# The first norm of a two-layer trunk: asking for, squaring and summing the second half of x earlier, with two blocks of constants later

### What does this kernel compute?

```python
mod = silu(c) @ w_ada[l] + b_ada[l]           # shift and scale are its first columns
h = _rms_norm(x, g_norm1) * (1.0 + sc1) + sh1
proj = h @ w_in
a, uv, p, r = jnp.split(proj, [2*GROUP_W, 4*GROUP_W, 5*GROUP_W], axis=-1)
qf, kf, qb, kb, v, g = jnp.split(r, 6, axis=-1)   # rotated heads
s = einsum('hpq,bnqhd->bnphd', ws, vh) + b        # the gate, which reads the late constants
```

### What was edited?

- The second half of x is asked for when the third modulation chunk is finished (mod_done) and not when the fourth chunk's weights have landed.
- ScalarE squares kt 0 to 3 in front of the copy of unit 0, kt 4 to 7 in front of that of unit 1. VectorE adds the pairs behind its products of units 0 and 1.
- TensorE sums in unit 2 and not in unit 4; Ln and Exp move along. Scales and shifts of layer 0 take the places of layer 1 (from unit 3 on).
- The 640 KB of spbf are asked for behind the chunk gu and not behind rq; TensorE waits for them ahead of the first gate's matmuls and no longer ahead of the first key transpose (which reads only the identity, loaded at the start).
- gb_tab (256 KB) is taken out of the tables' load and asked for by SyncE when state step 1 of layer 0 is done; VectorE waits for it ahead of the first gate's addition.

```diff
-STATS_AT = (4, 1)
-SCALE_DVE = ({5: 1, 6: 4, 7: 7}, {3: 1, 4: 4, 5: 7})
+STATS_AT = (2, 1)
+SCALE_DVE = {3: 1, 4: 4, 5: 7}
-SHIFT_AT = ({5: (0, 1, 2), 6: (3, 4, 5), 7: (6, 7)}, {3: (0, 1), 4: (2, 3), 5: (4, 5), 6: (6, 7)})
+SHIFT_AT = {3: (0, 1), 4: (2, 3), 5: (4, 5), 6: (6, 7)}
...
         def pe_key_transpose(e, l, h):
             if h == 0:
                 e.wait_ge(*qk_copied(l, 15))
-                e.wait_ge(sb_in.sem, sb_in.at())
...
         def pe_gate(e, l, ti, half):
+            if (l, ti, half) == (0, 0, 0):
+                e.wait_ge(sb_in.sem, sb_in.at())
...
         def act_heads(e, l):
+                if l == 0 and u < 2:
+                    for kt in range(4 * u, 4 * u + 4):
+                        act_sq(e, 0, 0, 1, kt)
                 e.wait_ge(rope_done.sem, rope_done.at(l, u))
...
-                if l == 0 and u in (1, 2):
-                    for kt in range(4 * u - 4, 4 * u):
-                        act_sq(e, 0, 0, 1, kt)
...
         def dve_heads(e, l):
-                if l == 0 and u in (2, 3):
-                    dve_pairs(e, 0, 0, 1, 4 * u - 8, 4 * u - 6)
+                if l == 0 and u < 2:
+                    dve_pairs(e, 0, 0, 1, 4 * u, 4 * u + 2)
...
         def dve_gate(e, l, ti, half):
+            if (l, ti, half) == (0, 0, 0):
+                e.wait_ge(gb_in.sem, gb_in.at())
...
         def gpsimd(e):
-                elif chunks[i] == ('rq', 0):
+                elif chunks[i] == ('gu', 0):
                     e.dma_start(out=sb[:, 0:rope_cols], in_=d_bf[:, 0:rope_cols]).then_inc(sb_in.mark(), 16)
...
         def sync(e):
-            e.wait_ge(*w_here(('ada', 0, FIRST_MODS[3])))
+            e.wait_ge(mod_done.sem, mod_done.at(0, FIRST_MODS[2]))
...
-            e.dma_start(out=sp[:, small_cols:NS], in_=d_sp[:, small_cols:NS]).then_inc(tab_in.mark(), 16)
+            e.dma_start(out=sp[:, tab_cols:NS], in_=d_sp[:, tab_cols:NS]).then_inc(tab_in.mark(), 16)
...
                 for i in (1, 3, 5, 7):
                     e.wait_ge(*step_done(l, i))
+                    if (l, i) == (0, 1):
+                        e.dma_start(out=sp[:, small_cols:tab_cols], in_=d_sp[:, small_cols:tab_cols]).then_inc(gb_in.mark(), 16)
```

More of the change, by code:

```diff
@@ L372, in _emit @@
         tab_in = Sig(prog, "tab_in", 16)
+        gb_in = Sig(prog, "gb_in", 16)
         sb_in = Sig(prog, "sb_in", 16)
@@ L875, in act_heads @@
                     act_rs(e, l, 0, 1)
-                for kt in SHIFT_AT[l].get(u, ()):
+                for kt in SHIFT_AT.get(u, ()):
                     act_shift(e, l, 0, 1, kt)
+                if l == 0 and u < 2:
+                    for kt in range(4 * u, 4 * u + 4):
+                        act_sq(e, 0, 0, 1, kt)
                 e.wait_ge(rope_done.sem, rope_done.at(l, u))
@@ L1188, in dve_heads @@
                 e.tensor_tensor(out=pst[:], in0=pst[:], in1=cosT[:, HS[half]], op=ALU.mult).then_inc(qk_rot.mark(l, u), 1)
-                if l == 0 and u in (2, 3):
-                    dve_pairs(e, 0, 0, 1, 4 * u - 8, 4 * u - 6)
-                if u in SCALE_DVE[l]:
-                    dve_scale(e, l, 0, 1, SCALE_DVE[l][u])
+                if l == 0 and u < 2:
+                    dve_pairs(e, 0, 0, 1, 4 * u, 4 * u + 2)
+                if u in SCALE_DVE:
+                    dve_scale(e, l, 0, 1, SCALE_DVE[u])
                 if u == 14:
@@ L1549, in sync @@
             small_cols = SP32_OFF['gb_tab'][0]
+            tab_cols = SP32_OFF['diffT'][0]
             e.dma_start(out=sp[:, 0:small_cols], in_=d_sp[:, 0:small_cols]).then_inc(sp_in.mark(), 16)
```

### What did one profiled run look like?

The page is one execution under the profiler, slowest core; times in us unless marked ns, Lnnn a source line. Parts: engine busy times, 40 slices in busy tenths (PEclk is TensorE's granted clock), DMA queues, the critical chain, the costliest instruction groups (busy, mean ns, idle before and its releaser), DMA issues.

```text
span 820.1 us, 13422 instructions; the slowest of 8 cores (818.3 to 820.1 us)
## 1 busy us (share of the span) xinstructions
PE 751.6 (92%) x4722; PEld 349.6 (43%) x4800; DVE 390.7 (48%) x637; ACT 313.2 (38%) x531; POOL 128.7 (16%) x162
## 2 busy tenths in 40 slices
PE   0378999999999999999999999999999999999994
PEld 0133445444444444444444454544444444444441
DVE  3346465767554646521337465767653222211244
ACT  2255454968611111131225336787921111111211
POOL 1214431201010101011124070300100000001100
PEclk9999999999999999999999999999999999999997
DMA  9999991797999999469999983492984646259994
GB/s 180 165 215 181 164 168 48 109 165 129 143 144 151 152 154 153 71 79 154 152 143 140 157 143 75 56 152 45 148 132 62 95 61 88 36 74 145 154 177 149
DMA packets 33310, 104.73 MB, mean 128 GB/s; under 512 B 2272, under 2 KB 3040, under 8 KB 32736
## 3 DMA queue, kind: packets, MB, share of 16 engines
q0 software_dynamic: 28928, 92.22, 75.8%
q1 hardware_dynamic: 4320, 11.67, 4.7%
HBM read 190.84 MB, written 5.24 MB: 239 GB/s over the span
## 4 chain that ended last, share of the span: by engine, by line
PE 80%; DMA 6%; DVE 5%; issue 5%; ACT 4%; DVEq 0%; POOL 0%; ACTq 0%; POOLq 0%
PE ps L483 47%; PE ps L792 18%; PE ps L761 4%; PE ps L536 3%; DMA wring<-w_rq 3%; DMA wring<-w_ada 3%; PE ps L613 2%; DVE ntmp L1149 1%; DVE xT_sb L1378 1%; PE ps L472 1%; PE ps L489 1%; PE ps L596 1%; PE ps L636 1%; DVE xT_sb L1155 1%; DVE ntmp L1278 0%
## 5 line engine op out<-in xcount | busy, mean ns | idle before, releaser
L483 PE MATMUL ps<-hT,wring 128*128 128x512 bf16 x1936 | 440.4, 381 | 12.3 <-ACT hT L851 3.1
L483 PEld LDWEIGHTS ps<-hT,wring 128*128 128x128 bf16 x1984 | 192.1, 98 | 246.5 <-issue 23.4
L792 PE MATMUL ps<-arena,wring 128*128 128x512 bf16 x690 | 152.1, 379 | 0.8
L1387 DVE TENSOR_TENSOR arena<-ps,arena 128x512 bf16<-128x512 f32 x88 | 60.8, 691 | 170.5 <-PE ps L483 166.2
L1058 ACT ACTIVATE arena<-ps 128x512 f32<-128x512 f32 x88 | 52.6, 597 | 223.8 <-PE ps L483 223.7
L1378 DVE SCALAR_TENSOR_TENSOR xT_sb<-ps,mod,xT_sb 128x512 f32<-128x512 f32 x64 | 48.0, 750 | 130.0 <-PE ps L792 110.1
L792 PEld LDWEIGHTS ps<-arena,wring 128*128 128x128 bf16 x704 | 68.7, 98 | 83.5 <-issue 0.9
L831 ACT ACTIVATE sqb<-xT_sb 128x512 bf16<-128x512 f32 x80 | 46.6, 621 | 126.0 <-DVE xT_sb L1378 110.6
L761 PE MATMUL ps<-yTm,wring 128*128 128x512 bf16 x250 | 57.0, 379 | 1.2 <-DVE yTm L1310 0.8
L1125 DVE CUSTOM_DVE_ANT_0 yTm<-yTm,arena,sp_sb 128x1024 bf16<-128x1024 bf16 x44 | 54.6, 1277 | 0.0
L1483 POOL DMA_DIRECT2D wring<-w_ffo x32 | 22.8, 714 | 190.0 <-PE ps L792 98.8
(11 more groups left out here) (150 smaller groups left out, 568.1 us busy)
## 6 DMA issues: line engine op xcount, KB each, us to landing
wring<-w_ffi POOLq DMA_DIRECT2D x22, 1024.0 KB, 12.2
wring<-w_ffo POOLq DMA_DIRECT2D x32, 704.0 KB, 9.4
yTm<-w_ada POOLq DMA_DIRECT2D x15, 1024.0 KB, 13.0
wring<-w_ada POOLq DMA_DIRECT2D x6, 1024.0 KB, 21.7
wring<-w_dg POOLq DMA_DIRECT2D x4, 1088.0 KB, 20.5
xT_sb<-xT SPq DMA_DIRECT2D x4, 1024.0 KB, 13.4
wring<-w_wo POOLq DMA_DIRECT2D x4, 1024.0 KB, 17.9
yT<-xT_sb SPq DMA_DIRECT2D x16, 256.0 KB, 6.0
```

The costliest lines, as they stand in the source:

```text
L483: ins = e.matmul(pst[:], lhsT=wv_kt(kt), rhs=hT[:, kt, HS[half]], start=(kt == 0), stop=(kt == 7))
L792: ins = e.matmul(pst[:], lhsT=wv[:, j, :], rhs=act[:, j, HS[half]], start=(j == 0), stop=(j == 21))
L1387: e.tensor_tensor(out=act[:, j, HS[half]], in0=big.of('Up', l, j, half)[:], in1=sgt[:, n % 2, :], op=ALU.mult).then_inc(big.by_dve.mark('U ...
```

### How fast was the old version?

| | us |
|---|---|
| median of 3 runs (821.8 to 902.21) | 822.38 |
| the profiled execution | 823.34 |
| its span on the slowest core (6) | 820.1 |
| spans of the 8 cores | 818.3 to 820.1 |
| mean granted TensorE clock of the cores | 0.982 to 0.996 |

### What was expected?

TensorE bounds the kernel behind some 80 us, and the head before it waits for data. Sum 4.4 us sooner, plus 0.9, less 1.8 for the clock: 3.5 off 822.38, so 818.9 us, range 816.8 to 821.5.

### Faster or slower?

The edit hardly moved the run time (-0.28%).

Twenty executions each gave medians of 823.43 us before and 821.31 us after: ratio 0.9972, 95% interval 0.9965 to 0.9979, that is some 2.3 us faster. Two more measurements of the same kernel, each beside the kernel before on one chip, gave ratios of 0.9968 (0.9954 to 0.9983) and 0.9969 (0.9957 to 0.9981). A few slow executions, 19 us or more longer and with a lower granted clock on the cores that took longer (three of the forty here, up to 948.39 us), count in the medians and are left out of the ratios and means. The profiled execution took 819.76 us, its slowest core spans 817.9 us. Rows of after are of that core 2; lines past 370 stand one to five further down than before.

A forecast was written before the change was run, and what follows sets the result against it.

The forecast's parts named there:

- x's request and landing: Head of the kernel: SyncE asks for x's second half 3.87 us sooner, its last part lands near 52.1 us.
- Key heads: Units 0 to 2: key weights displaced by x land later, second near 47 us, at no cost before the sum.
- The last squares begin when x lands: ScalarE's last four squares start at x's landing, 52.1 us, and take 2.19 us.
- The sum 4.4 us sooner: TensorE's sum of the second half's squares ends at 55.3 us against 59.66, all 4.4 us reaching unit 9.
- The clock: TensorE at half speed: one stretch in units 3 and 4 costs 1.8 us, unit 9 at full speed returns 0.9 us.
- The norm chain: Exp, scales and shifts between sum and unit 8: last shift 11.3 us behind the sum, its matmul due at 11.4.
- Together behind the sum: From the sum on: 11.6 us to unit 8's end as now, then 0.9 us gained and 1.8 lost by clock.
- Constants: Later spbf and gb_tab: w_ada 4 lands near 77.6 us, reader near 80, covered by 2 us; effect within 0.3 us.
- A: Rival, full clock: no half-speed stretch behind the new wait; 5.3 us gained, 817.1 us; chance 0.22.
- B: Rival: x lands little sooner, sum 2 us sooner, half-speed stretch; 1.5 us gained, 820.9 us; chance 0.16.
- C: Rival: w_ada 4 lands no sooner and TensorE meets it, gain cut at 1.4 us, 821.0 us; chance 0.08.
- D: Rival, slower: sum ends at 59.7 us, units 3 and 4 at half speed; 2.5 us lost, 824.9 us; chance 0.05.

The follow-up runs named there:

- sum_late: Changed kernel with squares, pairs, sum, scales and shifts of x's second half back at their old units, early request and late constants kept: 824.32 us, 1.0038 to before.
- sq_first: Changed kernel with all eight squares of the second half ahead of the copy of unit 0: 820.22 us, 0.9962 to the kernel before.
- const_early: Changed kernel with both blocks of constants asked for at their places of before: 821.26 us, 0.9996 to the kernel before.
- x_late: Changed kernel with the request for x's second half back at its place of before: 822.81 us, 1.002 to the kernel before.
- scale_order: Changed kernel, layer 0's scales reordered: VectorE does 1 in unit 4, 4 and 7 in unit 6; GpSimd 6 before 5: 821.7 us, 0.9971 to before.
- both: Changed kernel with all eight squares ahead of unit 0's copy and layer 0's scales reordered on VectorE and GpSimd: 820.45 us, 0.9963 to the kernel before.
- pool7: Changed kernel with layer 0's scales 0 to 6 on GpSimd and only 7 on VectorE, in unit 6: 821.27 us, 0.9971 to the kernel before.

### Why was the prediction right or wrong, point by point?

The time came out inside the range, 2.4 us above the number; the range held by its width, for several steps below did not. 1.05 us of that is the base: it was set on the 822.38 shown, where twenty executions gave 823.43. The rest is the gain, forecast as 3.5 us and measured as 2.1 between the medians.

- *x's request and landing.* Right. Forecast: the request 3.87 us sooner, x landed at 52.1. Measured: the request 4.4 us sooner in the mean, x landed at 51.9 on core 2. The key heads paid for it packet for packet, as said, but more than forecast (next point).
- *Key heads: the price on the path is nothing, unit 2 is done by about 53.* This step failed. The delay of the first key head had no term, and the second, put near 47, was waited for until 48.2 to 50.2 on five cores. Unit 0 began 3.0 us later in the mean; unit 2 ended at 55.8 on core 2 and 54.8 in the mean (eight starts at 52.6 and durations of 1.89 to 2.91 us). sum_late shows that price alone, 1.5 us or more at the sum; it sets the sum on cores 0 and 6 of the first profile and on every core of sq_first.
- *The last squares begin when x lands.* This failed too: squares 4 to 7 stand behind the copy of unit 0, and that behind TensorE's rotation. The prediction followed the copies held up by squares, not the squares held up by a copy. sq_first shows 1.7 us of it, of which 0.5 at most reaches the sum.
- *The sum 4.4 us sooner.* So mis-sized: 3.0 us. Unit 9 then starts 1.3 us sooner in the mean (69.6 for 70.9), not 2.6 to 4.4.
- *The clock: one half-speed stretch behind the sum, 1.8 us; 0.9 us back at unit 9.* The second held in its mechanism: unit 9 runs at full speed on all eight cores. Its size was too large: by its own rows it is 2.62 - 1.89 = 0.7 us, and before only four of eight cores had a slow unit 9, 0.6 us in the mean. The first fell: behind the sum no core shows a slow unit, and the way to the reader is 25.04 to 25.07 us on all. The slow stretches lie in front of the sum, in units 0 to 2, where they are part of the shortfall above.
- *The norm chain isn't in the way, 0.1 us of cover; if VectorE is 1 us later, 1 us comes back.* The condition came true, by another path. The prediction gave VectorE's scales no price of their own, though the trace behind the earlier trace rows had them long already, next to GpSimd:

```profile
62.77 1.56 DVE L1149 SCALAR_TENSOR_TENSOR ntmp<-xT_sb,modA,rs_n 128x512 f32<-128x512 f32 x1
...
65.45 1.78 DVE L1149 SCALAR_TENSOR_TENSOR ntmp<-xT_sb,modA,rs_n 128x512 f32<-128x512 f32 x1
```

There TensorE waited 0.25 to 0.42 us for VectorE. After the change it is 1.1 us on every core, not at unit 8 for hT, as the step had it, but at the rotations of two units before it.
- *Together behind the sum.* The forecast had 0.9 us lost from there on, measured 0.8 (25.06 for 24.28), by another route. Of 3.9 us for two more units, 2.27 us of waits for hT are gone, 1.6 us of half speed and load waits too, and 0.8 us of VectorE are new. The agreement of the two sums proves nothing.
- *Constants.* Right in its sizes: w_ada 4 at 77.6 as forecast, no reader waits, nothing late behind. Too mild in its weight: named as cover, it decides over all of the gain in the time (0.9997 without it).
- *Rivals.* A fell with the sum. B has the nearest time (1.5 us) and 2 us at the sum for 3.0 measured, but not its cause. C is near to what const_early made of the kernel, though C kept 1.4 us and const_early shows no gain clear of noise. D's mechanism, half speed behind the sum after a long stand, is x_late. None of the three signs named for a wrong forecast came (x after 54, key weights holding unit 2 or 3 beyond 55.3, unit 8 waiting for hT), and yet the sum was 1.4 us short: the signs were too coarse for the step that failed.

### What carries over to other kernels?

When work is moved ahead in one engine's order, ask both ways: what does it hold up, and what now stands ahead of it; the second is easily missed, and an operation's duration must be taken from a row with the same neighbours. Where a queue is full, an early request is paid by the loads beside it, and bringing the compute forward pays only if the next load comes forward as well: a deferral that measures as nothing alone can carry the whole gain. Differences of half a microsecond in one stretch are better read from that stretch on eight cores, or from the mean of the cores' spans, than from the time of the slowest, and only between runs of one chip. A gap is a cost only if the work around it takes longer as a whole.

### What did the runs show of the hardware?

- A VectorE scalar_tensor_tensor over 8 columns took 1.09 and 1.34 us beside GpSimd's tensor_tensor and 0.21 us alone; over 512 columns 1.62 and 1.78 us, and 0.73 alone. GpSimd's took 1.42 us each beside the full ones, 1.24 beside the short ones and 1.23 in pool7.
- The unit behind a stand of 2.52 us ran at half speed on core 3 of scale_order (3.48 us) and at full speed, granted clock 1.00, on core 6; behind 1.97 us it ran at half speed on core 2 of both (3.57 us) and at full speed on core 5 of pool7 (1.90 us). A wait may or may not be paid twice.
- A gap of 0.6 to 2.5 us within one group of 16 matmuls, put to "issue", varied from core to core and from run to run (one core of const_early had none). It stood behind the fourth matmul with the constants early and behind the fifth with them late. Its cause stays open.
